# A gate projection in two column halves, key norms by logarithm and exponential, and a fused row maximum

### Which function is being tuned?

```python
def block(h):
    h = h + 0.5 * swiglu(rmsnorm(h, ffn1_norm), ffn1_w_gate, ffn1_w_up, ffn1_w_down)
    proj = rmsnorm(h, mix_norm) @ w_in
    c_q, c_kv, k_r, q_na, k_na, v_na, g_a, g_b = split(proj)      # g_a, g_b: 1024 columns each
    o_a = mla_mixer(c_q, c_kv, k_r, ...)
    o_b = na_mixer(q_na, k_na, v_na, ...)
    merged = sigmoid(g_a) * (o_a @ w_branch_a) + sigmoid(g_b) * (o_b @ w_branch_b)
    h = h + merged @ w_out
    return h + 0.5 * swiglu(rmsnorm(h, ffn2_norm), ffn2_w_gate, ffn2_w_up, ffn2_w_down)

def mla_mixer(...):
    k = rmsnorm(concatenate([k_nope, k_rope]), k_head_norm)       # x * rsqrt(mean(x * x) + 1e-6)
    p = softmax(q @ k.T * scale)                                  # rows less their maximum
    return p @ v
```

### What does the change do?

The second gate becomes two jobs. The first (gbx) makes the first 256 of each 512 columns and stands before lat0, with its four pieces between nv.1 and nv.2 in the load order; the second (gb) makes the other 256 where gb stood. The key norm becomes `y = exp(-0.5 ln(s / 96))` on ScalarE and one Newton step `y * (1.5 - 0.5 s y^2 / 96)` on VectorE. Multiplying the scores by it and the row maximum become one VectorE instruction, and the maximum is negated in a small one. The order on all three engines is changed: S2 and S3 come earlier, and the norms are made earlier. One slot more stays open from the end of the first block on (`gate_at + 4 * SPLIT`), and the region at `sq_at` gives two slots instead of one.

```diff
-    late = ("... tq:0 lat0:3 ... kr3:3 S0:2 S1:3 gb:0 T0:2 S2:3 T1:1 uv1:2 uv2:0 NT:1 S3:3 V0:2 T2:0 "
-            "NV:1 V1:3 T3:0 V2:2 bb:1 ...")
+    late = ("... tq:0 gbx:3 lat0:2 ... kr3:3 S0:2 S1:3 gb:0 S2:3 T0:2 uv1:1 T1:0 S3:3 uv2:2 NT:1 V0:0 T2:2 "
+            "NV:1 V1:0 T3:3 V2:2 bb:1 ...")
...
-    pieces += [(f"nv.{k}", PIECE, "nv") for k in range(DK // 2)]
+    pieces += [(f"nv.{k}", PIECE, "nv") for k in range(2)]
+    pieces += [(f"gbx.{k}", PIECE, "gbx") for k in range(DK // 2)]
+    pieces += [(f"nv.{k}", PIECE, "nv") for k in range(2, DK // 2)]
...
-    pieces += [(f"gb.{k}", PIECE, "gb") for k in range(DK)]
+    pieces += [(f"gb.{k}", PIECE, "gb") for k in range(DK // 2)]
...
-                (gate_at + 4 * SPLIT, 4 * PIECE, last_down, "nv"),
+                (gate_at + 4 * SPLIT, 4 * PIECE, last_down, None),
...
-                (sq_at, 2 * TILE, "S3", None),
+                (sq_at, 8 * PIECE, "S3", None),
...
+            def gate_half(job_name):
+
+                p = begin(job_name)
+                pe.wait_ge(ev("xg_own"), 1)
+                for k in range(DK):
+                    arrived(pe, f"{job_name}.{k // 2}")
+                    c = SPLIT * (k % 2)
+                    mm = halves(f"{job_name}.{k // 2}", p, k, QUARTER, xg_own[:, k, :],
+                                ((c, c + QUARTER), (c + QUARTER, c + SPLIT)), k == 0, k == DK - 1)
+                    if k % 2:
+                        end(mm)
...
+            gate_half("gbx")
             latent("lat0")
...
             scores(1)
-            pe.wait_ge(ev("xg_own"), 1)
-            own_projection("gb", SPLIT)
-
+            gate_half("gb")
+            scores(2)
             turn_probs(0)
-            scores(2)
+            values_up(1)
             turn_probs(1)
-            values_up(1)
+            scores(3)
             values_up(2)
...
-            def key_rms(n):
+            def key_root(n):
+
                 released(act, f"kr{n}")
-                nc.scalar.activation(rk_m[:, n, :], rk_m[:, n, :], root, bias=eps[:, 0:1], scale=1.0 / QK
-                                     ).then_inc(ev("key_rms_ready"), 1)
+                if n > 0:
+                    act.wait_ge(ev("key_rstd_ready"), n)
+                own.after(nc.scalar.activation(key_y[:], rk_m[:, n, :], ACT.Ln, scale=1.0 / QK))
+                own.after(nc.scalar.activation(key_y[:], key_y[:], ACT.Exp, scale=-0.5))
+                nc.scalar.activation(key_ysq[:], key_y[:], square).then_inc(ev("key_root_ready"), 1)
...
             def key_rstd(n):
-                eng.wait_ge(ev("key_rms_ready"), n + 1)
-                own.after(recip(rk_m[:, n, :], rk_m[:, n, :]))
+
+                eng.wait_ge(ev("key_root_ready"), n + 1)
+                own.after(stt(rk_m[:, n, :], rk_m[:, n, :], -0.5 / QK, key_ysq[:], mul, mul))
+                stt(rk_m[:, n, :], rk_m[:, n, :], 1.5, key_y[:], add, mul).then_inc(ev("key_rstd_ready"), 1)
+                eng.wait_ge(ev("key_rstd_ready"), n + 1)
 
             def top(n):
...
-                frees(tt(two(prob[:, n % 2, :]), pair(JOB_PAIR[f"S{n}"]), two(rk_m[:, n, :]), mul), f"S{n}")
+                largest = neg_max[:, PAIRS + n:PAIRS + n + 1]
+                frees(nc.vector.tensor_tensor_reduce(two(prob[:, n % 2, :]), pair(JOB_PAIR[f"S{n}"]), two(rk_m[:, n, :]),
+                                                     1.0, NEG, mul, ALU.max, largest), f"S{n}")
                 released(eng, f"S{n}")
-                nc.vector.tensor_reduce(neg_max[:, PAIRS + n:PAIRS + n + 1], prob[:, n % 2, :], AX.X, ALU.max,
-                                        negate=True).then_inc(ev("m_max_ready"), 1)
+                nc.vector.tensor_scalar(largest, largest, -1.0, None, mul).then_inc(ev("m_max_ready"), 1)
```

More of the change, by code:

```diff
@@ L110, in job_list @@
     jobs += [(f"d{DUOS - 1}.{m}", None) for m in range(DK)]
-    late = ("q:0 hT:2 ga:3 ssx:1 rot:2 nk:1 rs:2 tq:0 lat0:3 uq:0 lat1:1 nks:2 lss:0 nv:3 uk0:1 uk1:2 kr0:0 uk2:1 "
[2 rows of a table removed]
+    late = ("q:0 hT:2 ga:3 ssx:1 rot:2 nk:1 rs:2 tq:0 gbx:3 lat0:2 uq:0 lat1:1 nks:2 lss:0 nv:3 uk0:1 uk1:2 kr0:0 uk2:1 "
[2 rows of a table added]
             "nss:2 G0:0 U0:1 G1:3 T.0:2 U1:1 D0:0 G2:3 T.1:2 U2:1 D1a:0 T.2:2 D1:0 D2:0")
@@ L182 @@
 SPLIT_NO = {n: k for k, n in enumerate(splits())}
+KEY_HI_ORDER = ("lat0", "lat1", "nv.0", "nv.1", "nv.2", "uk", "nv.3")
 KEY_PIECES = ("lat0", "lat1") + tuple(f"nv.{k}" for k in range(DK // 2)) + ("uk", "uv")
@@ L346, in build @@
         k_sq = mid.new("k_sq", [P, 2, T])
+        key_y = at("key_y", hid_at + 4 * PIECE, [P, T])
+        key_ysq = at("key_ysq", hid_at + 4 * PIECE + TILE, [P, T])
         mixer = Region(h_at, DK * TILE)
@@ L378, in build @@
         gate_a = at("gate_a", gate_at, [P, SPLIT])
-        gate_b = at("gate_b", gate_at + 4 * SPLIT, [P, SPLIT])
-        merged_b = at("merged_b", gate_at + 8 * SPLIT, [P, SPLIT])
+        gate_b = at("gate_b", silu_at + 4 * 4 * HALF, [P, SPLIT])
+        merged_b = at("merged_b", hid_hi_at + 12 * SPLIT, [P, SPLIT])
         h2_sq = merged_b
@@ L383, in build @@
         na_PT = at("na_PT", na_PT_at, [P, 2, PAIRS, P])
-        assert gate_at + 12 * SPLIT <= silu_at and 8 * PAIRS * P <= 4 * 4 * HALF and place[0] <= nc.sbuf_usable_end
+        assert 4 * SPLIT <= TILE and 8 * PAIRS * P <= 4 * 4 * HALF and place[0] <= nc.sbuf_usable_end
         last_up, last_down = f"b{DUOS - 1}.3", f"d{DUOS - 1}.7"
@@ L611, in key_split_hi, with key_hi_done, key_split @@
             job(eng, hi_place[name][1])
-            copy(key_hi[name][:], slot(name)[:]).then_inc(ev(f"{name}_hi_done"), 1)
+            copy(key_hi[name][:], slot(name)[:]).then_inc(key_hi_done(name)[0], 1)
+        def key_hi_done(name):
+            return (ev("uv_hi_done"), 1) if name == "uv" else (ev("key_hi_done"), KEY_HI_ORDER.index(name) + 1)
+        def key_split(name):
+            c = KEY_PIECES.index(name)
+            return (ev("lat_w_split"), c + 1) if c < KL else (ev("key_w_split"), c - KL + 1)
         def key_split_lo(eng, name):
-            eng.wait_ge(ev(f"{name}_hi_done"), 1)
+            eng.wait_ge(*key_hi_done(name))
             eng.tensor_tensor(lo_part(name)[:], slot(name)[:], key_hi[name][:], ALU.subtract
-                              ).then_inc(ev(f"{name}_split"), 1)
+                              ).then_inc(key_split(name)[0], 1)
         def key_weight(name, cols):
@@ L623, in key_arrived @@
         def key_arrived(eng, name):
-            eng.wait_ge(ev(f"{name}_split"), 1)
+            eng.wait_ge(*key_split(name))
         def three_products(dst, w, r, first, last):
@@ L864, in own_projection @@
                     arrived(pe, f"{job_name}.{k}")
-                    lhs = xg[:, k, 0:OWN] if job_name != "gb" else xg_own[:, k, :]
-                    end(halves(f"{job_name}.{k}", p, k, n, lhs, cols, k == 0, k == DK - 1))
+                    end(halves(f"{job_name}.{k}", p, k, n, xg[:, k, 0:OWN], cols, k == 0, k == DK - 1))
+            def gate_half(job_name):
[8 more added lines that the diff above has]
+                        end(mm)
             pe.wait_ge(load_mat, 16)
@@ L1101, in _ @@
             end(mm)
-            scores(3)
             outputs(0)
@@ L1363, in _ @@
             job(act, "rs")
-            frees(nc.scalar.activation(two(rot_sum[:]), pair(JOB_PAIR["rs"]), copy), "rs")
+            frees(nc.scalar.activation(two(rot_sum[:]), pair(JOB_PAIR["rs"]), ACT.Identity, bias=eps[:, 2:3]), "rs")
             released(act, "nk")
@@ L1377, in _ @@
             key_split_hi("nv.2")
+            act.wait_ge(ev("k_rope_ready"), 1)
+            job(act, "gbx")
+            frees(nc.scalar.activation(gate_b[:, 0:QUARTER], bank(JOB_PAIR["gbx"])[:, 0:QUARTER], copy,
+                                       scale=own_rstd[:, 0:1]), "gbx")
             latent_squares(0)
@@ L1427, in _ @@
             keys(1)
-            key_rms(0)
             keys(2)
+            key_root(0)
             keys(3)
-            key_rms(1)
+            key_root(1)
             job(act, "tmq")
@@ L1434, in _ @@
                                        copy), "tmq")
-            for n in range(2, PAIRS):
-                key_rms(n)
+            key_root(2)
             def values(n):
@@ L1466, in _ @@
             values(0)
+            key_root(3)
             act.wait_ge(ev("na_max_ready"), 1)
@@ L1474, in _ @@
             job(act, "gb")
-            frees(nc.scalar.activation(gate_b[:], bank(JOB_PAIR["gb"]), copy, scale=own_rstd[:, 0:1]), "gb")
+            frees(nc.scalar.activation(gate_b[:, QUARTER:], bank(JOB_PAIR["gb"])[:, 0:QUARTER], copy,
+                                       scale=own_rstd[:, 0:1]), "gb")
             turned(0)
             exponents(2)
+            values(1)
             turned(1)
-            values(1)
+            exponents(3)
             values(2)
@@ L1485, in _ @@
                                        copy), "NT")
-            exponents(3)
             head_outputs(0)
@@ L1930, in _ @@
```

(15 more changed lines are left out.)

### What does the profiler show before the change?

One profiled execution on the slowest core, in us unless ns is written; L12 is line 12 of the kernel. 1 busy time (PEld: TensorE's weight loads), 2 busy tenths in 40 slices (PEclk: granted clock), 3 DMA queues, 4 the chain that ended last, 5 costly groups with the idle time before them and its releaser, 6 DMA issues. The chain is left out here.

```text
span 569.9 us, 9710 instructions; the slowest of 8 cores (565.9 to 569.9 us)
## 1 busy us (share of the span) xinstructions
PE 547.8 (96%) x4079; PEld 468.1 (82%) x4079; DVE 397.5 (70%) x497; ACT 208.4 (37%) x294; POOL 46.6 (8%) x31
## 2 busy tenths in 40 slices
PE   5999989999999999999999999999999999999976
PEld 5999989999999999999999999985987846533321
DVE  3998899897988889797988887562866894200000
ACT  4454423433424434233434432053723656020000
POOL 2311100000000000000000000051183200000000
PEclk7899999999999999999999999999999999999999
DMA  8982124222324241332324241399998779999995
GB/s 209 330 288 80 64 86 139 83 75 72 114 75 148 75 148 39 110 112 74 115 72 144 66 130 34 120 287 320 305 319 296 252 216 321 327 342 311 314 329 215
DMA packets 30923, 101.99 MB, mean 179 GB/s; under 512 B 3616, under 2 KB 5152, under 8 KB 30880
## 3 DMA queue, kind: packets, MB, share of 16 engines
q1 hardware_dynamic: 30336, 100.84, 55.2%
q10 hardware_dynamic: 544, 0.54, 0.3%
HBM read 100.56 MB, written 0.26 MB: 177 GB/s over the span
## 5 line engine op out<-in xcount | busy, mean ns | idle before, releaser
L630 PE MATMUL ps<-xo_hi,slot_lo 128*128 128x264 f32 x288 | 81.6, 283 | 0.0
L1604 DVE SCALAR_TENSOR_TENSOR h<-ps,h 128x528 f32<-128x528 f32 x88 | 61.6, 702 | 23.5 <-PE ps L771 18.6
L630 PE MATMUL ps<-xo_hi,w_op_b 128*128 128x264 f32 x252 | 71.6, 284 | 1.0 <-DVE hid L1655 0.6
L630 PE MATMUL ps<-xo_lo,w_op_b 128*128 128x264 f32 x252 | 71.8, 285 | 0.0
L630 PE MATMUL ps<-xo_hi,w_op_a 128*128 128x264 f32 x252 | 71.4, 283 | 0.3 <-DVE silu L1655 0.3
L630 PE MATMUL ps<-xo_lo,w_op_a 128*128 128x264 f32 x252 | 71.6, 284 | 0.0
L771 PE MATMUL ps<-hid_hi,down_hi 128*128 128x264 f32 x320 | 64.6, 283 | 1.7 <-DVE h L1604 1.7
L771 PE MATMUL ps<-hid_lo,down_hi 128*128 128x264 f32 x320 | 64.9, 284 | 0.0
L771 PE MATMUL ps<-hid_hi,slot_lo 128*128 128x264 f32 x320 | 64.8, 284 | 0.0
L630 PEld LDWEIGHTS ps<-xo_hi,slot_lo 128*128 128x128 f32 x288 | 54.2, 188 | 0.0
L1256 ACT ACTIVATE hid_hi<-hid 128x528 fp32r<-128x528 f32 x22 | 14.0, 646 | 108.0 <-DVE hid L1671 99.9
(11 more groups left out here) (307 smaller groups left out, 1146.4 us busy)
## 6 DMA issues: line engine op xcount, KB each, us to landing
slot<-weights SPq DMA_DIRECT2D x164, 512.0 KB, 12.1
slot<-weights SPq DMA_DIRECT2D x19, 384.0 KB, 17.2
slot<-weights SPq DMA_DIRECT2D x8, 448.0 KB, 3.5
h<-xT SPq DMA_DIRECT2D x8, 264.0 KB, 9.3
m_k<-rot ACTq DMA_DIRECT2D x2, 264.0 KB, 10.4
na_bias<-bias SPq DMA_DIRECT2D x1, 416.0 KB, 13.2
slot<-weights SPq DMA_DIRECT2D x1, 256.0 KB, 12.9
out<-merged SPq DMA_DIRECT2D x1, 256.0 KB, 2.2
```

Source lines behind the costliest of these rows:

```text
L630: mm = nc.tensor.matmul(dst, x, y, start=first and n == 0, stop=last and n == 2)
L1604: stt(two(h[:, m, :]), banks(b), 0.5, two(h[:, m, :]), mul, add).then_inc(h_added, 1)
```

### How long did it take before?

| what | before |
|---|---|
| median of 2 runs | 572.39 us (571.51 to 573.27) |
| the profiled execution | 571.67 us |
| span of its slowest core | 569.9 us |
| TensorE busy | 547.8 us, 96% |
| VectorE busy | 397.5 us, 70% |
| ScalarE busy | 208.4 us, 37% |
| read from HBM by this core | 100.56 MB, 177 GB/s over the span |
| granted TensorE clock, all cores | 0.991 to 0.997 |

### Did it help?

The kernel needs nearly the same time, 0.27% more.

The changed kernel took 574.17 us (median of 21 runs) against 572.63 us for the kernel before (median of 20 runs): a ratio of 1.0027, with a 95% interval of 1.0019 to 1.0035. It is 1.6 us slower, where 5.9 us of gain had been forecast. The profiled execution took 573.43 us, its slowest core had a span of 571.6 us.

What follows compares the result with a forecast made beforehand. The prediction took the weight stream to bound the kernel at its end. It summed 6.6 us from the stream and 0.8 us from waits, less 1.5 us for held slots, to 5.9 us gained: 566.5 us, range 562.5 to 572 us.

Steps and rivals of the forecast that it cites:

- The kernel is bound at its end by the weight stream, which has a hole between 430 and 460 us: End of the kernel: a 33.76 us weight transfer closes the chain of waits; the hole loses 7.1 us of transfer time.
- Half of the gate moved ahead frees slots and moves transfers forward, 6.6 us, with 1.5 us taken off for slots held anyway: Near 413 us: four gate pieces used early free 2.1 MB of slots, 6.6 us at 318 GB/s, less 1.5 us.
- VectorE sheds 8 us, little of which shows, but 0.8 us of TensorE's waits goes: Norms: four 3.45 us reciprocals become two vector steps each, 1.4 us together; TensorE's 0.8 us idle at 450 to 460 us goes.
- ScalarE has room for the three activations: ScalarE, busy 5.53 and 5.20 us of ten, can take over a logarithm, an exponential and a square.
- The strongest way to end slower was a wait of TensorE for value and query weights at 415 to 425 us: Gate pieces loaded ahead of these weights delay TensorE; every slot frees 3.1 us later, giving 575.5 us; slower had chance 0.03.

### Why was the prediction wrong?

The main cause of the measured outcome is the table loads on ScalarE. The new norm of each head pair runs a logarithm and then an exponential, and each of them loads its table anew: eight loads of 1.28 us between 451 and 474 us, where the kernel before had one. With only the logarithm replaced by a copy the kernel took 566.98 us, with it 573.03 us, on the same chip (one execution each): 6.1 us. The spans of single cores at a clock of 0.98 or more, from ten executions, do not overlap: 560.7 to 564.3 us against 567.0 to 571.2 us.

Step by step:

- *The kernel is bound at its end by the weight stream, which has a hole between 430 and 460 us.* This is right where TensorE's granted clock is 1.00. The kernel before waits 5.5 us for weights in its tail.
- *Half of the gate moved ahead frees slots and moves transfers forward, 6.6 us, with 1.5 us taken off for slots held anyway.* This is right in mechanism and a little large in size. The DMA share from 440 to 450 us rose from 0.58 to 0.99. With the gate halves alone the kernel took 0.993 (0.9907 to 0.9952) of the time before, 4.0 us less, where the sum had 5.1 us. The stream did win nearly what was forecast: the DMA shares of the six stretches of ten from 430 to 490 us add up to 5.07 before and to 5.67 with the gate halves alone, 6.0 us of transfer. (The 6.6 us were reckoned at 318 GB/s as the fullest stream; from 480 to 490 us the kernel before moved 344 GB/s.) But then TensorE bound the end, without a wait for weights in its tail. What was missed is what the gate did where it stood: a 7.0 us job that covered the waits for the softmax. Halved, it left 2.7 us more idle time on TensorE from 450 to 490 us, and on the slowest core a clock of 0.83 in the last ten of them.
- *VectorE sheds 8 us, little of which shows, but 0.8 us of TensorE's waits goes.* The durations were right: 3.45 us became 1.42 us, and the whole busy time fell by 11.1 us. It bought nothing: the replacement went through ScalarE first, and VectorE then waited for it. The wait of 0.8 us was for VectorE's addition that completes a pair's sum of squares, and 0.6 us of it was still there.
- *ScalarE has room for the three activations.* This is the step that failed. The room was read from ScalarE's busy time, 5.53 and 5.20 us in ten, and the table loads and the engine's order stood in the sum at nothing. ScalarE needs 4.5 us for each norm where the square root took 0.74 us; it was busy 27.2 of the 30 us from 450 to 480 us, against 17.6 us before. And it works in order: the norm of the first pair stood ahead of the fourth pair's keys, whose bank TensorE needed (2.5 us), and later norms ahead of exponentials (2.2 and 2.6 us). With the new norms alone, the gate and the row maximum as before, on a chip where the clock was 0.81, the kernel took 1.0103 (1.0073 to 1.0133) of the time before, 6.0 us more. Without the loads the new activations and order cost little: the whole change with the copy for the logarithm took 566.98 us, and the gate halves alone 565.5 to 566.3 us.
- *The strongest way to end slower was a wait of TensorE for value and query weights at 415 to 425 us.* It did not come: TensorE was busy for all of 400 to 450 us after the change. The slower side was reached by a way that the forecast did not name.

How the sum comes out at 1.6 us and no more, in the two profiles of the first measurement: from 450 to 490 us TensorE idled 8.4 us, against 2.0 us before. Its granted clock was 0.87, 0.96, 0.89 and 0.76 in the four stretches of ten, against 1.00, which on the busy time there is 1.0 + 0.3 + 0.7 + 2.4 = 4.4 us of clock (an estimate from those rows). Less 0.8 us that the kernel before had idled between 410 and 430 us, that makes 10.0 us; the first transposition of the merged rows did begin 9.6 us later, at 498.36 and not 488.76 us. At the end 2.0 us were left (the last block of matmuls behind a weight transfer began at 567.4 and not 565.4 us). A TensorE that is 9.6 us late finds its weights there, and 7.6 us of the delay vanish between these two points: its idle time is 1.3 us and not 6.5 us, and its busy time 67.7 us and not 70.1 us, as four matmuls behind a wait take 1.08 us and in an unbroken run 0.90 us.

Core 2 of the same execution shows the same hiding: it began that transposition at 495.32 us, 3.0 us earlier than the slowest core, and its span was 570.5 us, only 1.1 us shorter. The waits for weights that hide the delay are the ones which the gate halves were to remove, and the stream tells it too: its shares from 430 to 490 us add up to 4.95, so the 6.0 us won are gone again, and 1.2 us more (an estimate from those rows). The gains of the two parts could not be added to each other; the second part spent the first.

The Trainium skill, "ScalarE: Activation LUTs", section "Table sets: the hidden batching unit", says that a logarithm followed by an exponential takes one load, since one set holds both functions. This case's trace differs: each head pair has two loads of 1.28 us, and the measurement decides. Its section "What ACT_TABLE_LOAD costs" gives about 1283 ns for the load, with which the trace agrees, and about 1380 ns more of draining for each switch, which is not seen here: from the end of the logarithm (459.44 us) to the start of the exponential (460.76 us) are 1.32 us.

### What carries over to other kernels?

An expensive instruction replaced by two functions on another engine is priced with the table loads between them, and the place to look is that engine's order, not its mean busy share. An engine that is half idle still holds up whoever waits for the result behind the new work. When a job is moved ahead to feed the weight stream, ask what it covered where it stood. And where the end waits for a stream, a delay ahead of it hides in that wait, so that a part of a change that costs 6 us may be seen only as a gain that fails to come: measure the parts alone.

### What did the runs show of the hardware?

The experiments ran on two chips. On the first of them the granted clock was 0.81 from about 405 us almost to the end in all four kernels that were profiled, with stretches lower still around long waits (0.71 with the norms alone), and the kernel before took 584.83 us there, against 572.63 us at its first measurement and about 570 us on the second chip. 0.81 is neither of TensorE's two levels of 1.2 and 2.4 GHz. The Trainium skill, "TensorE: Matmul & The Clock Gate", section "Seeing it yourself", tells of a third state, 13/16 of the clock, set for a whole die once three of its cores run dense matmuls. The value of 0.81 agrees. The condition alone does not account for this case: on the same chip the clock was 0.99 to 1.00 up to 400 us with TensorE busy for 389 to 391 of the 400 us, and on the second chip all eight cores had mean clocks of 0.98 and more with the same kernels. What set it is open. The sign of the gate's move goes with it: a ratio of 0.993 where the clock was 1.00, and 1.0017 (1.0008 to 1.0027) where it was 0.81 and the profile of the gate halves shows no wait for weights in the tail.

Idle time cost TensorE more than itself. In the kernel after, shorter stretches, with the same columns, show the clock around the wait of 2.65 us that ended at 478.49 us:

```profile
474.00:478.00 4.00, 1.84 (x8) 1.15 (x7) 2.85 (x6) 4.00 (x14) 0.00 (x0) 0.98 1.00 320
478.00:482.00 4.00, 3.51 (x14) 1.74 (x15) 1.98 (x7) 2.47 (x6) 0.00 (x0) 0.50 0.46 160
482.00:486.00 4.00, 4.00 (x30) 2.36 (x28) 1.32 (x5) 1.88 (x4) 0.00 (x0) 0.66 0.45 137
486.00:490.00 4.00, 4.00 (x86) 3.33 (x82) 0.00 (x0) 2.47 (x8) 0.00 (x0) 1.00 1.05 261
```

The clock stood at its lower level, 0.50 or 1.2 GHz, from 478 to 482 us, behind that wait, and matmuls with 512 columns that had taken 0.39 us each before it took 0.61 to 0.63 us from 481.68 us on. Not every core paid this: core 0 of the same execution idled 4.0 us from 470 to 480 us, and its clock was 1.00 there and in the next ten.
